# A linear-attention recurrence in two interleaved flows: the distance between the flows, the place of the input shifts, and the engine of the norm's squares

## The chip, the cores and the metric

The kernel runs on one core of one Trainium2 chip. The metric is the device time of one execution in microseconds; the figure for the kernel before is the median of three runs. Engines are named as the profile names them: PE is TensorE (PEld its weight loads), DVE is VectorE, ACT is ScalarE, POOL is GpSimd, SP is the engine that issues the DMAs.

## The reference, cut to what matters

Two transformer blocks over 1024 tokens of width 1024 are computed in float32. The change is in the second block, in its recurrent branch. For 8 heads of 64 columns it computes

```python
f = feat + mu * (prev(feat) - feat)          # token shift, prev: the token before
r, k, v, wd, ad = split(f)
w = exp(-0.6065 * sigmoid(w0 + tanh(wd) @ w_decay_up))
a = sigmoid(a0 + ad @ w_iclr_up)
kk = k * k_k / norm(k * k_k);  k = k * (1 + (a - 1) * k_a)
S = S * w_t + (S @ -kk_t) (kk_t * a_t) + v_t k_t      # one step per token
y_t = S @ r_t
y = (y - mean) * rsqrt(var + eps) * gn_gain + gn_bias   # per head
y = (y + sum(r * k * r_k) * v) * silu(z)
```

Beside it the block has a large input projection, u @ w_in, whose output tiles are the recurrence's inputs (r, k, v in tiles "f", the gate z) and the inputs of the later branches.

## The kernel before, in words

The kernel is written as five programs, one per engine, with semaphores between them; every engine runs its instructions in the order of its program. The recurrence is cut into 16 units: a pair of heads (128 partitions, j = u // 4) by 256 tokens (h = u % 4), each unit in 4 chunks of 64 tokens. Within a chunk the steps are turned into products: gram matrices, the inverse of a triangular matrix by repeated squaring, a plan, and a chain of four small state updates that alone depends on the unit before. Then come the norm over a head, the gain, the bonus and the gate.

Each engine's program holds the same generator `unit(il, u)`, cut by `yield` into turns, with the same number of turns on every engine. The class `Interleave` (L568) runs two flows of units: flow 0 the even ones, flow 1 the odd ones. Each flow has its own buffers (a `Slot`) and its own three PSUM banks. `units_all` (L590) first runs flow 0 alone for OFFSET calls (L565, 15), of which the first is the wait LOAD_US of unit 0; then in every turn one turn of flow 0 and one of flow 1, in this order on every engine. Behind them `fill` (L576) puts dense steps of the input projection: a yield returns planned microseconds, they are added to a credit, and each 0.68 of credit buys one dense step, three 128x128 by 512 products (L1003 to L1005), or, once in nine, a pause where the tile is finished. All products of the projection are done sooner or later; `rest` (L605) does what the units have left over. The line `while il.units < u: yield 0` keeps a unit from its chain until the unit before is at its last chain step. When flow 0 has ended, `late` runs one step in each turn and LATE_STEPS more (10); its steps prepare the other branch's latent inputs.

The turns of a unit on TensorE (function at L1011), numbered from 0: decay and rate (0, L1055), sums of the squared kk (2, L1034), its spread over the head's columns (4, L1042), transposes L1076 and the bonus L1083 (7), grams L1100 and first inverse products L1122 (8 and 9), inverse products L1132 (10 to 15), plan L1204 (16, 17), the chain L1222 to L1226 (18 to 21), the centre L1233 (22), sums of the squares (23, L1034), spread (24, L1042). Turns 1, 3, 5, 6 and the last hold nothing for TensorE.

VectorE (L2420) makes in turns 0, 1 and 3 the shifts of k, r and v by the helper `shifted` (L2409: a difference, L2411, then a multiply-add, L2413), each behind a wait for its load. Its bonus product is L2501 (turn 7), the gram masks L2521 (8 and 9), the copies of inverse products L2538 and L2541 (11 to 15), the chain L2582 and L2590, the centring L2599, the norm's last steps L2606 to L2610, the gate L2614. ScalarE (L1726) has the sigmoids (turn 0, L1746), exponentials (1 and 4, L1751, L1758), transposed copies (7, L1772), inverse copies L1793 (10 and 13), Silu (18, L1821) and the square of the centred output (22, L1830). GpSimd (L2981) raises the sums to the power and spreads them (turns 2 and 23, L2852, L2998), adds identity matrices (L3035), and for the first unit of each pair of heads clears the state (L3059). GpSimd and ScalarE also split the projection's weights into two parts (L2846, L1448).

SP (L3339) issues the three loads of unit u + 2 in turn 7 of unit u (L3326), when unit u no longer needs the buffers, the gate's load in turn 9 and the store of the output in the last turn.

Of the kernel before, what the change touches and what calls it, by code (L numbers as in the profile page):

```python
# [10 lines left out]
ALU = mybir.AluOpType  # L11
# [137 lines left out]
def build(nc, a, out):  # L149
    ctx = ExitStack()  # L150
    with ctx:
# [107 lines left out]
        NU = 16  # L259
# [304 lines left out]

        STAGE_US, NAT_US, GRAM_US, INV_US, PLAN_US, CHAIN_US, NORM_US, LOAD_US, OFFSET = 0.94, 1.1, 0.8, 0.6, 0.7, 0.67, 0.54, 9, 15  # L565
        LANDED, LATE_STEPS = 8, 10

# [101 lines left out]
        def pe_program(e, w):  # L669
# [341 lines left out]
            def unit(il, u):  # L1011
# [223 lines left out]
                yield NORM_US  # L1235
                head_sums(E1, norm_a[u, "yc2"], "gn")
                yield STAGE_US
                head_spread("gn", (norm2_v, (u, "scaled")))
                yield NORM_US
# [192 lines left out]
        def act_program(e, w):  # L1432
# [293 lines left out]
            def unit(il, u):  # L1726
# [97 lines left out]
                for c in range(CU_):  # L1824
                    if c == CU_ - 1:
                        il.units += 1
                    yield CHAIN_US
                w.wait_ge(*norm2_v[u, "yc"])
                w.wait_ge(*inv_v[u, "z2"])
                e.activation(E1[:, :], S.YT[:, :], ACT.Square).then_inc(norm_a.sem, norm_a.up((u, "yc2")))  # L1830
                yield NORM_US
                yield STAGE_US
                yield NORM_US
                yield NORM_US
# [178 lines left out]
        def dve_program(e, w):  # L2013
# [406 lines left out]
            def unit(il, u):  # L2420
# [11 lines left out]

                def loaded(m):
                    w.wait_ge(*d_f[n][m][u])
                    if h == 0:
                        w.wait_ge(*zero_p[u, "previous"])

# [19 lines left out]
                else:  # L2457
                    w.wait_ge(*prep_v["wa", 3])
                loaded(1)
                shifted(S.FK, TM, vec("mu", 4 + j), (u, "k1"))  # L2460
                w.wait_ge(*prep_v[u, "k1"])
# [4 lines left out]
                e.tensor_tensor_scan(CU[:, :], RST[:, 0:TU], SG[:, :], 0.0, ALU.mult, ALU.add).then_inc(*did("cu"))  # L2466
                loaded(0)
                shifted(S.FR, TM, vec("mu", j), (u, "r1"))
                yield STAGE_US
                head_mean("kk", 256 + 64 * n, None, None, 1e-24)  # L2470
                yield STAGE_US
                loaded(2)
                w.wait_ge(*prep_v[u, "r1"])
                shifted(S.FV, TM, vec("mu", 8 + j), (u, "v1"))
                w.wait_ge(*prep_a[u, "e1"])
# [77 lines left out]
                copied("d4", "d4", 0, S.BD[:, :, :])  # L2553
                yield INV_US
                yield INV_US
                w.wait_ge(*inv_mm[u, "z1"])
# [7 lines left out]
                for part, (name, dst, other) in enumerate((("mt", S.MTS[:, :, :], DG[:, :, :]), ("q", S.QSS[:, :, :], AR[:, 1]))):  # L2564
# [3 lines left out]
                    e.tensor_tensor(dst, pv, other, ALU.add).then_inc(plan_v.sem, plan_v.up((u, name)))  # L2568
                yield PLAN_US
                yield PLAN_US  # L2570

                while il.units < u:
                    yield 0
                for c in range(CU_):
                    if not (h == 3 and c == CU_ - 1):
                        w.wait_ge(*chain_mm[u, "state", c])
                        w.wait_ge(*plan_a[u, "g"])
                        if c:
                            w.wait_ge(*chain_mm[u, "y", c - 1])
                        elif u:  # L2580
                            w.wait_ge(*chain_mm[u - 1, "y", CU_ - 1])
                        e.tensor_tensor(S2[:, (c + 1) % 2, :], psum((u, "sp", c))[:, 0:64], S.GS[:, c, :], ALU.add).then_inc(  # L2582
                            chain_v.sem, chain_v.up((u, c)))
                    if c == CU_ - 1:
                        il.units += 1
                        w.wait_ge(*chain_mm[u, "y", CU_ - 1])
                        w.wait_ge(*plan_a[u, "y"])
                        if before >= 0:
                            w.wait_ge(*d_y[n][before])
                        e.tensor_tensor(YT[:, :], psum((u, "yb"))[:, 0:TU], S.YL[:, :, :].rearrange("p c t -> p (c t)"), ALU.add).then_inc(  # L2590
                            chain_v.sem, chain_v.up((u, "y")))
                    yield CHAIN_US

# [4 lines left out]
                w.wait_ge(*chain_v[u, "y"])  # L2598
                e.tensor_tensor(YT[:, :], YT[:, :], psum((u, "center"))[:, 0:TU], ALU.subtract).then_inc(*normal("yc"))  # L2599
                yield NORM_US  # L2600
                head_mean("gn", 288 + 64 * n, 1.0 / 64, 64e-5, None)
                yield STAGE_US
                w.wait_ge(*prep_mm[u, "gn", "spread"])
                w.wait_ge(*norm_a[u, "yc2"])
                w.wait_ge(*norm2_v[u, "yc"])
                e.tensor_tensor(YT[:, :], YT[:, :], psum((u, ("gn", "spread")))[:, 0:TU], ALU.mult).then_inc(*normal("scaled"))  # L2606
# [225 lines left out]
        def pool_program(e, w):  # L2832
# [148 lines left out]
            def unit(il, u):  # L2981
# [73 lines left out]
                if h == 0:  # L3055
                    if u:
                        w.wait_ge(*chain_v[u - 1, CU_ - 2])
                        w.wait_ge(*chain_mm[u - 1, "y", CU_ - 1])
                    e.memset(S2[:, 0, :], 0.0).then_inc(*did("state"))  # L3059
# [6 lines left out]
                yield STAGE_US  # L3066
                yield NORM_US
                yield NORM_US

# [61 lines left out]
        def sp_program(e, w):  # L3131
# [207 lines left out]
            def unit(il, u):  # L3339
# [30 lines left out]
                yield STAGE_US  # L3370
                yield NORM_US
                w.wait_ge(*norm2_v[u, "gated"])
# [159 lines left out]
```

## Time and profile before

| | us |
|---|---|
| median of 3 runs | 1837.92 (1837.25 to 1840.15) |
| the profiled execution's own time | 1836.31 |
| its span, first to last instruction | 1834.5 |
| TensorE busy in the span | 1787.0 (97%) |
| VectorE busy | 912.9 (50%) |
| ScalarE busy | 826.7 (45%) |
| GpSimd busy | 443.8 (24%) |

The profile is of one execution. Busy times of TensorE include ends that are modelled, so a busy TensorE is not one at its peak, and its idle time is what is left behind those ends. A wait row names the waiting line, the line that released it, the total in us, how often and the longest. The share of busy time is a mean over stages with different limits; the stage that is changed has its own window below.

### The profile page before, as it was taken

To read this page: it belongs to the slowest core of one execution; us is meant where nothing else is said; L and a number is where in the kernel's file an instruction comes from. 1 tells how busy PE (TensorE), PEld (TensorE's weight loads), DVE (VectorE), ACT (ScalarE), POOL (GpSimd) and SP (SyncE) were. 2 spreads that over 40 slices of the span, in tenths; PEclk is the share of its full clock that TensorE was granted. 3 is DMA by queue.
4 is the path that set the end of the run, shared out by engine and by line. 5 is a ranking of instruction groups with operands and counts; after the bars stand their busy time and mean duration, and the time that the engine had idled before them with its cause. 6 is when DMAs were issued, how large, how long until landed. Compare 5 with 4: busy or idle time off the path is not lost.

```text
span 1834.5 us, 39079 instructions
## 1 busy us (share of the span) xinstructions
PE 1787.0 (97%) x16429; PEld 1425.6 (78%) x16429; DVE 912.9 (50%) x1992; ACT 826.7 (45%) x1798; POOL 443.8 (24%) x459
## 2 busy tenths in 40 slices
PE   9999999999999999999999999999999999999998
PEld 8997766788887789876776777777777886668887
DVE  5667766333533546024454554555544157775513
ACT  5346666333543534234444444444443256655421
POOL 5650000111111441223232333232323201002221
PEclk9999999999999999999999999999999999999999
DMA  5143310233334232332212222222223220005432
GB/s 195 48 168 94 89 44 1 93 97 118 99 98 141 94 126 84 107 100 79 65 62 62 74 65 63 70 65 65 67 74 102 87 89 13 1 1 195 154 146 92
DMA packets 146007, 159.93 MB, mean 87 GB/s; under 512 B 15092, under 2 KB 123960, under 8 KB 145832
## 3 DMA queue, kind: packets, MB, share of 16 engines
q1 hardware_dynamic: 145800, 157.37, 26.8%
q8 instruction: 130, 2.13, 0.5%
q14 instruction: 45, 0.37, 0.1%
q0 software_dynamic: 32, 0.07, 0.0%
HBM read 110.53 MB, written 52.62 MB: 89 GB/s over the span
## 4 chain that ended last, share of the span: by engine, by line
PE 89%; ACT 5%; DVE 3%; issue 1%; POOL 1%; DMA 1%; DVEq 0%; POOLq 0%; ACTq 0%; SPq 0%
PE ps L1003 9%; PE ps L701 7%; PE ps L1004 7%; PE ps L1005 7%; PE ps L702 7%; PE ps L703 7%; PE ps L1132 4%; PE ps L816 3%; PE ps L795 3%; PE ps L895 3%; PE ps L896 3%; PE ps L897 3%; PE ps L803 3%; PE ps L1321 3%; PE ps L1344 2%; PE ps L1331 2%
## 5 line engine op out<-in xcount | busy, mean ns | idle before, releaser
L2846 POOL TENSOR_TENSOR t<-t,t 128x512 fp32r<-128x512 f32 x183 | 239.5, 1321 | 794.6 <-ACT t L1448 773.7
L1003 PE MATMUL ps<-t,t 128*128 128x512 f32 (+2 forms) x720 | 291.9, 405 | 1.5 <-POOL t L2846 1.5
L701 PE MATMUL ps<-t,t 128*128 128x256 f32 (+2 forms) x872 | 282.2, 324 | 1.7 <-ACT t L1455 1.0
L702 PE MATMUL ps<-t,t 128*128 128x256 f32 (+2 forms) x872 | 276.4, 317 | 0.0
L703 PE MATMUL ps<-t,t 128*128 128x256 f32 (+2 forms) x872 | 276.4, 317 | 0.0
L1005 PE MATMUL ps<-t,t 128*128 128x512 f32 (+2 forms) x720 | 268.4, 373 | 0.0
L1004 PE MATMUL ps<-t,t 128*128 128x512 f32 (+2 forms) x720 | 268.3, 373 | 0.0
L701 PEld LDWEIGHTS ps<-t,t 128*128 128x128 f32 x872 | 165.7, 190 | 18.3 <-issue 6.9
L703 PEld LDWEIGHTS ps<-t,t 128*128 128x128 f32 x872 | 165.7, 190 | 10.4
L702 PEld LDWEIGHTS ps<-t,t 128*128 128x128 f32 x872 | 165.9, 190 | 10.2 <-issue 0.4
L1003 PEld LDWEIGHTS ps<-t,t 128*128 128x128 f32 x720 | 135.8, 189 | 37.4 <-issue 14.7
L1005 PEld LDWEIGHTS ps<-t,t 128*128 128x128 f32 x720 | 135.9, 189 | 25.4
L1004 PEld LDWEIGHTS ps<-t,t 128*128 128x128 f32 x720 | 136.4, 189 | 15.9
L2160 DVE TENSOR_REDUCE t<-ps 128x1 f32<-128x1024 f32 (+7 forms) x128 | 126.4, 988 | 35.5 <-PE ps L795 34.2
L1448 ACT ACTIVATE t<-t 128x512 fp32r<-128x512 f32 x182 | 108.1, 623 | 78.3 <-DMA t<-in_w_out 30.5
L2852 POOL TENSOR_TENSOR t<-t,t 128x1 f32<-128x1 f32 (+3 forms) x68 | 72.3, 1064 | 169.4 <-DVE t L2023 60.2
L1724 ACT ACTIVATE t<-ps 128x512 f32<-128x512 f32 (+2 forms) x90 | 49.4, 549 | 140.9 <-PE ps L1005 140.7
L3035 POOL TENSOR_TENSOR t<-t,t 128x256 f32<-128x256 f32 x64 | 47.0, 734 | 246.1 <-DVE t L2521 121.6
L895 PE MATMUL ps<-t,t 128*128 128x512 f32 x256 | 100.9, 394 | 0.0
L897 PE MATMUL ps<-t,t 128*128 128x512 f32 x256 | 99.7, 390 | 0.0
L896 PE MATMUL ps<-t,t 128*128 128x512 f32 x256 | 99.7, 389 | 0.0
L1132 PEld LDWEIGHTS ps<-t,t 64*64 64x64 f32 x3328 | 62.7, 134 | 41.4 <-issue 19.1
(272 smaller groups left out, 3237.2 us busy)
## 6 DMA issues: line engine op xcount, KB each, us to landing
t<-in_w_in SPq DMA_DIRECT2D x53, 512.0 KB, 5.8
zgate_spill<-t SPq DMA_DIRECT2D x20, 512.0 KB, 3.2
tile_bias<-t SPq DMA_DIRECT2D x16, 576.0 KB
t<-tile_bias SPq DMA_DIRECT2D x8, 1152.0 KB, 5.9
t<-zgate_spill SPq DMA_DIRECT2D x16, 512.0 KB, 4.0
feat_spill<-t SPq DMA_DIRECT2D x13, 512.0 KB, 3.3
tile_bias<-band_bias SPq DMA_DIRECT2D x48, 128.0 KB
t<-values_and_gates SPq DMA_DIRECT2D x96, 64.0 KB
```

The lines of the kernel that those rows point to most:

```text
L701: e.matmul(dst, lh, rh, start=k == 0, stop=False)
L702: e.matmul(dst, lh, rl, start=False, stop=False)
L703: m = e.matmul(dst, ll, rh, start=False, stop=k == n - 1)
L895: e.matmul(dst, AH[:, x, tile128(i)], hi[:, k, :], start=x == 0, stop=False)
L896: e.matmul(dst, AH[:, x, tile128(i)], lo[:, k, :], start=False, stop=False)
L897: m = e.matmul(dst, AL[:, x, tile128(i)], hi[:, k, :], start=False, stop=x == 7)
L1003: e.matmul(dst, lh, rh, start=k == 0, stop=False)
L1004: e.matmul(dst, lh, rl, start=False, stop=False)
L1005: m = e.matmul(dst, ll, rh, start=False, stop=k == 7)
L1132: i = e.matmul(ps[x][to:to + 64, first + width * m:first + width * m + width], lhs[pq, MP * x + m], rhs(pq, MP * x + m), start=True, stop= ...
L2160: e.tensor_reduce(NMX[:, z % 16:z % 16 + 1], src, X, ALU.max, negate=True).then_inc(top.sem, top.up(key or z))
L2846: e.tensor_tensor(WLO[wslot(b)][:, o], WST[:, o], WHI[wslot(b)][:, o].bitcast(F), ALU.subtract).then_inc(w_lo.sem, w_lo.up((b, p)))
```

## The change

- OFFSET goes from 15 to 5, so that flow 1 starts when flow 0 has done its load wait and turns 0 to 3; LATE_STEPS goes from 10 to 20.
- A unit gets a 27th turn: between the sums of the squares and their spread there is one turn more on every engine.
- The shifts of unit u + 2 are made on VectorE in light turns of unit u: v in turn 13, k in turn 17, r in turn 19. Only units 0 and 1 make their own, in turns 0, 1 and 3.
- The squares of the centred output are made by VectorE (a product of YT with itself into E1) right behind the centring, in place of ScalarE's Square.
- The clearing of the state waits for the previous unit's chain product before last, in place of its last one and a VectorE step.

```diff
-        STAGE_US, NAT_US, GRAM_US, INV_US, PLAN_US, CHAIN_US, NORM_US, LOAD_US, OFFSET = 0.94, 1.1, 0.8, 0.6, 0.7, 0.67, 0.54, 9, 15
-        LANDED, LATE_STEPS = 8, 10
+        STAGE_US, NAT_US, GRAM_US, INV_US, PLAN_US, CHAIN_US, NORM_US, LOAD_US, OFFSET = 0.94, 1.1, 0.8, 0.6, 0.7, 0.67, 0.54, 9, 5
+        LANDED, LATE_STEPS = 8, 20
...
@@ pe_program @@
-                head_sums(E1, norm_a[u, "yc2"], "gn")
+                head_sums(E1, norm2_v[u, "yc2"], "gn")
                 yield STAGE_US
+                yield NORM_US
                 head_spread("gn", (norm2_v, (u, "scaled")))
...
@@ act_program @@
-                w.wait_ge(*norm2_v[u, "yc"])
-                w.wait_ge(*inv_v[u, "z2"])
-                e.activation(E1[:, :], S.YT[:, :], ACT.Square).then_inc(norm_a.sem, norm_a.up((u, "yc2")))
...
@@ dve_program @@
+                def shift_input(of, m):
+                    buf, name = ((S.FR, "r1"), (S.FK, "k1"), (S.FV, "v1"))[m]
+                    w.wait_ge(*d_f[n][m][of])
+                    if of % 4 == 0:
+                        w.wait_ge(*zero_p[of, "previous"])
+                    shifted(buf, TM, vec("mu", 4 * m + of // 4), (of, name))
+
+                def shift_next(m):
+                    if u + 2 < NU:
+                        shift_input(u + 2, m)
...
-                loaded(1)
-                shifted(S.FK, TM, vec("mu", 4 + j), (u, "k1"))
+                if before < 0:
+                    shift_input(u, 1)
...
-                loaded(0)
-                shifted(S.FR, TM, vec("mu", j), (u, "r1"))
+                if before < 0:
+                    shift_input(u, 0)
...
-                loaded(2)
-                w.wait_ge(*prep_v[u, "r1"])
-                shifted(S.FV, TM, vec("mu", 8 + j), (u, "v1"))
+                if before < 0:
+                    w.wait_ge(*prep_v[u, "r1"])
+                    shift_input(u, 2)
...
                 copied("d4", "d4", 0, S.BD[:, :, :])
                 yield INV_US
+                shift_next(2)
                 yield INV_US
...
                 yield PLAN_US
+                shift_next(1)
                 yield PLAN_US
...
+                    if c == 1:
+                        shift_next(0)
                     yield CHAIN_US
...
                 e.tensor_tensor(YT[:, :], YT[:, :], psum((u, "center"))[:, 0:TU], ALU.subtract).then_inc(*normal("yc"))
+                w.wait_ge(*norm2_v[u, "yc"])
+                e.tensor_tensor(E1[:, :], YT[:, :], YT[:, :], ALU.mult).then_inc(*normal("yc2"))
                 yield NORM_US
                 head_mean("gn", 288 + 64 * n, 1.0 / 64, 64e-5, None)
                 yield STAGE_US
+                yield NORM_US
...
@@ pool_program @@
-                        w.wait_ge(*chain_v[u - 1, CU_ - 2])
-                        w.wait_ge(*chain_mm[u - 1, "y", CU_ - 1])
+                        w.wait_ge(*chain_mm[u - 1, "y", CU_ - 2])
```

## Rows read from the trace of the kernel before

**Rows 1.** the page's engine table: busy us, share of the span, instructions

```profile
PE 1787.0 (97%) x16429; PEld 1425.6 (78%) x16429; DVE 912.9 (50%) x1992; ACT 826.7 (45%) x1798; POOL 443.8 (24%) x459
```

**Rows 2.** the recurrence by a window: length, then each engine's busy us (x instructions)

```profile
805.00:1415.00 610.00, 588.09 (x8625) 444.32 (x8624) 305.36 (x776) 267.48 (x556) 187.77 (x230) 1.00 0.23 70
```

**Rows 3.** TensorE's waits in that window: waiter <- releaser, us, times, longest

```profile
PE ps L1132 <- ACT t L1793: 8.9, 13, 1.9
PE ps L1083 <- DVE t L2501: 5.4, 8, 1.5
PE ps L1042 <- POOL t L2998: 3.4, 6, 1.4
PE ps L1222 <- POOL t L3059: 2.0, 1, 2.0
PE ps L1122 <- DVE t L2521: 1.3, 2, 1.0
PE ps L1132 <- DVE t L2541: 0.6, 2, 0.3
```

**Rows 4.** timeline of TensorE at the bonus, undelayed and delayed: start, us, line

```profile
824.82 0.60 PE L1076 MATMUL ps<-t,t 128*128 128x128 f32 x4
825.26 0.62 PE L1083 MATMUL ps<-t,t 128*128 128x256 f32 x2
...
1005.59 0.66 PE L1076 MATMUL ps<-t,t 128*128 128x128 f32 x4
1006.68 0.67 PE L1083 MATMUL ps<-t,t 128*128 128x256 f32 x2 [0.44 <-DVE t L2501]
```

**Rows 5.** timeline, ScalarE and TensorE, at one of the L1793 waits

```profile
1171.02 1.28 ACT L1751 ACT_TABLE_LOAD   x1
...
1172.94 1.13 ACT L1793 ACTIVATE t<-ps 128x256 f32<-128x256 f32 x3
...
1174.12 0.90 PE L1132 MATMUL ps<-t,t 64*64 64x64 f32 x32 [1.87 <-ACT t L1793]
```

**Rows 6.** timeline of TensorE at unit 0's spread

```profile
820.15 0.71 PE L1042 MATMUL ps<-t,t 128*128 128x128 f32 x4 [1.42 <-POOL t L2998]
820.62 0.48 PE L1003 MATMUL ps<-t,t 128*128 128x512 f32 x1
```

**Rows 7.** timeline of TensorE between dense and unit products

```profile
1018.21 0.39 PE L1005 MATMUL ps<-t,t 128*128 128x512 f32 x1
1018.52 0.93 PE L1132 MATMUL ps<-t,t 64*64 64x64 f32 x48
1019.38 0.50 PE L1003 MATMUL ps<-t,t 128*128 128x512 f32 x1
1019.72 0.40 PE L1004 MATMUL ps<-t,t 128*128 128x512 f32 x1
1019.96 0.40 PE L1005 MATMUL ps<-t,t 128*128 128x512 f32 x1
```

**Rows 8.** timeline: TensorE's inverse products and VectorE behind them

```profile
977.35 1.30 PE L1132 MATMUL ps<-t,t 64*64 64x64 f32 x48
...
978.72 0.42 DVE L2538 TENSOR_TENSOR t<-ps,t 128x256 f32<-128x256 f32 x1 [1.53 <-PE ps L1132]
...
979.72 0.15 DVE L2441 TENSOR_SCALAR t<-ps 128x4 f32<-128x4 f32 x1
```

**Rows 9.** single lines: L2411, L2501 (ns min/median/max), and the landing of L3326's loads

```profile
L2411 DVE TENSOR_TENSOR t<-t x52: 397/415/1452, 773.7 to 1360.1; 128x256 f32<-128x256 f32 x52
...
L2501 DVE SCALAR_TENSOR_TENSOR t<-t,t,t x16: 468/474/831, 824.6 to 1371.2; 128x256 f32<-128x256 f32 x16
...
DMA to landing us min/median/max: 1.9/2.4/7.3
```

**Rows 10.** groups by line and form in the stage: count, busy us, mean ns

```profile
L2610 DVE TENSOR_TENSOR t<-t,t 128x256 f32<-128x256 f32 x16 | 6.8, 426 | 0.6
...
L2590 DVE TENSOR_TENSOR t<-ps,t 128x256 f32<-128x256 f32 x16 | 6.6, 413 | 1.7 <-PE ps L1226 1.7
```

More of the change, by code:

```diff
@@ L1827, in unit @@
                     yield CHAIN_US
-                w.wait_ge(*norm2_v[u, "yc"])
-                w.wait_ge(*inv_v[u, "z2"])
-                e.activation(E1[:, :], S.YT[:, :], ACT.Square).then_inc(norm_a.sem, norm_a.up((u, "yc2")))
                 yield NORM_US
                 yield STAGE_US
-                yield NORM_US
+                for _ in range(2):
+                    yield NORM_US
                 yield NORM_US
@@ L2431, in did @@
                     return prep_v.sem, prep_v.up((u, name))
[L2433 to L2436, printed above, removed]
+                def shift_input(of, m):
[7 more added lines that the diff above has]
+                        shift_input(u + 2, m)
                 def head_mean(key, c0, mul, add, floor):
@@ L2602, in unit @@
                 yield STAGE_US
+                yield NORM_US
                 w.wait_ge(*prep_mm[u, "gn", "spread"])
-                w.wait_ge(*norm_a[u, "yc2"])
-                w.wait_ge(*norm2_v[u, "yc"])
+                w.wait_ge(*norm2_v[u, "yc2"])
                 e.tensor_tensor(YT[:, :], YT[:, :], psum((u, ("gn", "spread")))[:, 0:TU], ALU.mult).then_inc(*normal("scaled"))
@@ L3066, in unit @@
                 yield STAGE_US
-                yield NORM_US
-                yield NORM_US
+                for _ in range(3):
+                    yield NORM_US
             def late():
@@ L3370, in unit @@
                 yield STAGE_US
-                yield NORM_US
+                for _ in range(2):
+                    yield NORM_US
                 w.wait_ge(*norm2_v[u, "gated"])
```

## The prediction

> **What bounds the kernel now.** I read the page's engine table first: TensorE is busy 1787.0 of 1834.5 us [rows 1]. Only the recurrence is changed, so I cut that stage out by a window. From 805 to 1415 TensorE is busy 588.09 of 610 us, VectorE 305 and ScalarE 267 [rows 2]. TensorE sets the end, and its work stays what it is: the same unit products, the same dense products. What can change is the time in which it waits in this stage, and the price of going to and fro between the small products of a unit and the large dense ones. The 22 us of idle time there are 1.2% of the whole and cap the first.
>
> The waits by releaser say what they are [rows 3]: 8.9 us for ScalarE's copies of the inverse (L1793), 5.4 for VectorE's bonus product (L2501), 3.4 for GpSimd's spread (L2998), 2.0 for GpSimd's clearing of the state (L3059), 1.9 for VectorE's masks and copies; 32 waits, 21.6 us. Idle time begins only behind the modelled end of the product before: at L1083 an undelayed issue comes 0.44 us after the group before it and a delayed one 1.09, so 0.65 is lost where 0.44 counts as idle [rows 4]. I estimate that each of the 32 lost 0.15 more than it shows: 26 us in truth.
>
> **The turns.** Before, a unit has 26 turns, and flow 1 starts after 15 calls of flow 0: 15 + 8 x 26 = 223 turns of 610/223 = 2.7 us. After, 5 + 8 x 27 = 221. I number a unit's turns from 0: 0 decay, 2 sums, 4 spread, 7 transposes and bonus, 8 to 11 grams, 12 to 15 inverse, 16 and 17 plan, 18 to 21 chain, 22 centre, 23 sums, then spread (24 before, 25 after), last the gate. After, flow 1 is at turn p-4 when flow 0 is at p. Unit 1 needs unit 0's state in its turn 18, when unit 0 is at 22, so no turn is lost at that gate.
>
> **Part 1, ScalarE's waits.** The timeline shows one: a table load of 1.28 us and two exponentials of the one flow stand on ScalarE ahead of the other's inverse copies, and TensorE idles 1.87 us [rows 5]. The square, too, holds ScalarE until VectorE has centred. After, the turns with table loads (0, 1) of the unit behind meet turns 4 and 5 of the unit ahead, and those of the unit ahead meet 23 and 24: no inverse copy stands behind them, and the square has left. All 13 waits go: 8.9 + 13 x 0.15 = 10.9 us. The Silu of turn 18 stands behind the copies that turn 14 of the other unit needs, not ahead.
>
> **Part 2, spread and state.** The norm's spread gets a second turn, 2.7 us for a wait of some 0.4. Of the six waits at L1042 unit 0's first stays, 1.42 us [rows 6]: gone 2.0 + 5 x 0.15 = 2.7. The clearing of the state is now released by the chain product before last, and unit u-1's chain is done some 20 turns earlier: gone 2.0 + 0.15 = 2.2. Of VectorE's waits at L1122 and L1132 (1.9 + 4 x 0.15) I take half: 1.2.
>
> **Part 3, the bonus wait.** Flow 1's turn 7 now falls beside flow 0's turn 11. In VectorE's queue flow 0's three copies out of PSUM, which wait for TensorE's products of this same turn, stand ahead of flow 1's bonus product, and TensorE's bonus matmul waits for that. From the start of those 48 products: they end after 0.93 [rows 7]; VectorE starts 0.07 later (977.35 + 1.30 to 978.72) and is at the next operation 1.00 after that [rows 8]; the bonus product takes 0.47 [rows 9]; TensorE resumes 0.05 later, as 1174.12 behind 1172.94 + 1.13 [rows 5]. That is 2.52 us. Without a wait L1083 issues 0.86 [rows 7] + 0.44 [rows 4] = 1.30 after the start. So 1.2 us in each of the eight odd units, 10 us, in place of 5.4 + 8 x 0.15 = 6.6. Bounds: 0.65 each, as the delayed one of [rows 4] (5 us), and 1.6 with the bonus product at its longest, 0.83 [rows 9] (13 us).
>
> **Part 4, the late scaling.** Flow 0's turn 25 (scaled, gained, bonus, 0.43 each by L2610) stands on VectorE ahead of flow 1's last chain step and sum (0.41 for the sum [rows 10], some 0.2 for the step), and the centre of the next turn waits for the sum. From the spread's issue: 0.71 [rows 6] + 0.07 + 1.28 + 0.61 + 0.05 = 2.7 us. TensorE meanwhile has spread and chain, 0.47 [rows 6] + some 0.35, dense steps for 1.1 (the planner's 1.21/0.68 = 1.8 steps, of which 8 in 9 multiply, 0.69 each by [rows 7]) and 0.3 for the change of kind: 2.2. So 0.5 x 8 = 4 us, between 0 and 8.
>
> **Part 5, shifts and squares.** The shifts (two instructions each, 48 pairs as before) move from turns 0, 1 and 3 to turns 13, 17 and 19 of the unit ahead in the same slot. Their loads are still issued in turn 7 and land 2.4 us later, 7.3 at most [rows 9]; turn 13 is 6 x 2.7 = 16 us later. Dense work hides them. In turn 19 the other unit's copy of its turn 15 stands behind a shift of about 1 us and is just covered by two dense steps: 1 us in all. The square on VectorE is a product of two SBUF operands; the nearest row is L2610, 0.43 [rows 10], the ends are L2411's 0.40 and 1.45 [rows 9]. From the centre to the sums it makes 0.62 (two matmuls, as L1083's [rows 4]) + 0.07 + 0.43 + 0.43 + 0.05 = 1.6 us on VectorE, against about 2.1 of chain, dense steps and changes on TensorE: covered by 0.5. SP issues its loads and stores in the order of the turns as before. Unit 1 makes its own shifts beside unit 0's: 2 us once, between 0 and 5.
>
> **Part 6, going to and fro.** Turns 1, 3, 5, 6, 24 and 26 hold no unit product. At the old distance such turns never met; now flow 0's 1, 3 and 5 meet one of flow 1, and three dense groups in 27 turns run into the next. About 218 dense groups become 194. A change of kind costs [rows 7] 0.31 instead of 0.24 going in, 0.34 instead of 0.24 at the first dense product and some 0.15 at the end of the unit's: 0.3, less some 0.15 for unit products that now follow each other. 24 x 0.15 = 3.6 us, between 0 and 8.
>
> **Sum.** Gone: 10.9 + 2.7 + 2.2 + 1.2 + 6.6 + 3.6 = 27. New: 10 + 4 + 1 + 2, and 1 for chance collisions, 18. Net -9 us. The profiled execution took 1836.31, 1.6 less than the median of 1837.92. 1836.3 - 9 = 1827.3, so **1829** as a median.
>
> **Rivals.** *A, VectorE against GpSimd.* L2411, of two SBUF operands, takes 0.42 as a rule and 1.45 at worst, while L2610, late in the unit, means 0.43 [rows 9, 10]. If the squares and the bonus products now fall on GpSimd's work, the squares take 1.0 more, 0.45 beyond their cover (x 16 = 7 us), and the bonus products 0.36 (x 8 = 3): 1829 + 10 = 1839, no change. Against it: L2411's median is near its minimum, so few are long. The Trainium skill ("SBUF — State Buffer", section "SBUF: two separate sides") has GpSimd and a VectorE instruction with two SBUF inputs take one port pair as an exclusive lock, a rule against moving the square off ScalarE; L2411's spread agrees, L2610 shows that the lock need not be met. *B, slower: VectorE's queue in turns 11 to 15.* After the bonus wait, flow 1's masks (four of 0.42) queue behind three leftover products, and flow 0's inverse copies behind masks and shift. If TensorE then waits in turns 13, 14 and 15 as well, 0.65 us each plus 0.15, that is 3 x 0.8 x 8 = 19: 1848. It decides from 13 us of such waits on, 1.6 in each period of 27 turns. For it: VectorE has some 3 us of work in turn 11, more than a turn. Against it: turns 12 to 16 hold about 2 us or less, and TensorE's own wait lengthens turn 11. *C, the change moves the waits and removes none:* 26 us of waits remain under other names, and the fewer changes of kind are lost to new ones: 1838.
>
> **Chances.** Forecast 0.62, its own range 1820 to 1834; A and C together 0.22; B 0.16. A measurement of this kernel tells about 0.2%, 3.7 us, from no change. So faster 0.62, same 0.22, slower 0.16. The low end takes parts 3, 4 and 6 at their better bounds in part; the high end takes in A and C and stops short of B: 1820 to 1842.
>
> **What would show it.** In the waits of the recurrence: L1132 for L1793 nearly gone, L1222 gone, L1042 down to unit 0's; L1083 for L2501 at about 1 us, eight times; L1233 for L2590 new and small. TensorE's idle time in the stage down from 22 to about 15. Wrong if waits at L1122 or L1132 for VectorE of 10 us and more appear (B), or if the new square's mean is over 0.8 (A).

## The result, and the profile after

The changed kernel takes 1818.49 us (median of 4 runs, 1816.98 to 1818.94) against 1838.07 for the kernel before in the same comparison (4 runs, 1837.25 to 1840.15). The ratio is 0.9894, with a 95% interval of 0.9882 to 0.9906: 19.6 us gone, where 9 had been forecast. The direction was right; the time lies 1.5 us below the low end of the range.

The page's engine table of the kernel after, to be read beside [rows 1]: 17 us less of busy time on TensorE, with the same 16429 products. VectorE has 16 instructions more (the squares) and ScalarE 32 fewer (16 squares, 16 table loads).

```profile
PE 1769.9 (97%) x16429; PEld 1424.6 (78%) x16429; DVE 925.1 (51%) x2008; ACT 797.3 (44%) x1766; POOL 450.2 (25%) x459
```

The recurrence by a window of the kernel after, columns as in [rows 2], cut where TensorE has issued 8626 products, one more than in [rows 2]:

```profile
805.00:1397.00 592.00, 570.10 (x8626) 441.84 (x8625) 314.24 (x780) 235.88 (x520) 193.96 (x229) 1.00 0.24 72
```

610 us have become 592. TensorE's busy time fell by 18.0 us, from 588.09 to 570.10, and its idle time did not fall: 21.9 us before, 21.9 after. All of the gain lies in TensorE's own time, for which the prediction had put 3.6 us (its part 6), and none, on balance, in the waits, for which it had put 5.4.

TensorE's waits in that stage after (waiter, releaser, us in all, times, longest). Lines behind L1700 have moved: L1794 is the old L1793, L2506 the bonus product L2501, L2546 the old L2541, L2597 the old L2590, L3009 the old L2998, L3069 the old L3059.

```profile
PE ps L1083 <- DVE t L2506: 10.8, 9, 2.3
PE ps L1042 <- POOL t L3009: 4.1, 3, 1.6
PE ps L1222 <- POOL t L3069: 3.2, 2, 1.6
PE ps L1233 <- DVE t L2597: 1.8, 3, 0.6
PE ps L1204 <- DVE t L2546: 1.0, 2, 0.9
PE ps L1132 <- issue: 0.6, 1, 0.6
PE ps L1034 <- ACT t L1749: 0.4, 2, 0.2
```

Against [rows 3]: the 8.9 us for ScalarE's inverse copies are gone to the last, the bonus wait has doubled as forecast, and the spread and the clearing, which were to go, are there still.

**Where TensorE's own time went.** The next fence is a timeline of TensorE after, in a turn in which both flows use small tiles: flow 0's chain (L1222 to L1226) stands directly beside flow 1's plan (L1204).

```profile
944.20 0.39 PE L1004 MATMUL ps<-t,t 128*128 128x512 f32 x1
944.42 0.40 PE L1005 MATMUL ps<-t,t 128*128 128x512 f32 x1
944.75 0.27 PE L1222 MATMUL ps<-t,t 64*64 64x64 f32 x1
...
944.98 0.22 PE L1226 MATMUL ps<-t,t 64*64 64x64 f32 x1
945.03 1.16 PE L1204 MATMUL ps<-t,t 64*64 64x64 f32 x64
946.12 0.50 PE L1003 MATMUL ps<-t,t 128*128 128x512 f32 x1
946.46 0.39 PE L1004 MATMUL ps<-t,t 128*128 128x512 f32 x1
```

One dense product follows another after 0.22 to 0.23 us. A 64x64 product behind a dense one starts 0.33 after it, and behind a run of them the second dense product comes 0.34 after the first; [rows 7] have 0.31 and 0.34 for the same two. Between the two units' small steps there is next to nothing: L1226 to L1204 in 0.05 us. Now the same view in a later stretch, where a unit's 128-wide products stand among dense ones:

```profile
1391.75 0.39 PE L1005 MATMUL ps<-t,t 128*128 128x512 f32 x1
1391.98 0.61 PE L1042 MATMUL ps<-t,t 128*128 128x128 f32 x4
1392.34 0.47 PE L1003 MATMUL ps<-t,t 128*128 128x512 f32 x1
1392.65 0.39 PE L1004 MATMUL ps<-t,t 128*128 128x512 f32 x1
```

Here the way in costs 0.23 us, no more than between dense products. On the way out the first dense product comes early and the second late: from the first of the four to the second dense product it is 0.67 us, which is 0.11 for each of the four and 0.23 for a dense one, and nothing more. So the price is paid not between a unit and the projection, as the prediction had it, but between 128-wide tiles and 64x64 tiles: once for each run of 64x64 products. (The decay's 64x128 products, L1055, pay as much on the way in, 0.32 us; every kernel has the same 64 of them, and they are not counted here.) A unit has such products in its turns 8 to 21, 14 of them. Two flows at the distance d have one in 14 + d turns of a period, as long as that is less than the period. Before, with d = 14 and 26 turns, that is every turn; after, with d = 4 and 27 turns, it is 18, in each of some eight periods. Counted in the order of TensorE's products, the runs of 64x64 products fell from 209 to 144, and the groups of dense products from 222 to 200.

To see price and wait apart I took the distance from start to start of neighbouring products, over this stage (from the first decay product to the product behind the last dense one). For each pair of neighbouring lines, told apart by what stands ahead of them, the lowest fifth over all kernels is the price, and what a pair takes beyond it is waiting. The limits of this account: a pair that nearly always waits a little has that wait counted as price, and the choice of what stands ahead (the product, the group, its shape) moves the columns of issue and waiting by up to 8 us. The fall of issue time from before to after then lies between 12 and 22 us, where the table has 17. The stage and the two counts do not depend on it. My table, in us:

```
kernel                    median   stage   own issue   waiting   64x64 runs   dense groups
before                    1838.1   658.3   626         32        209          222
after                     1818.5   640.4   609         32        144          200
distance_alone            1839.7   663.8   610         54        142          198
all_but_distance          1845.2   667.4   629         39        216          229
split_fill                1832.6   655.7   628         27        197          302
second_first              1818.7   640.4   609         31        144          200
square_on_scalar          1817.5   641.3   609         33        144          200
shifts_at_home            1822.3   643.8   609         35        144          200
no_27th_turn              1823.6   647.3   609         38        142          198
eight_behind              1824.0   650.6   617         34        175          215
three_behind              1819.5   640.6   611         30        134          212
three_turns_swapped       1807.2   630.1   609         21        144          200
swapped_and_early_clear   1801.7   624.6   608         16        144          200
```

Fitted to before, after and split_fill alone, a run of 64x64 products costs some 0.25 us and a dense group some 0.07. The other lines are the test of that. TensorE's busy time over the same stage needs no prices and goes the same way: 636.4 us before, 618.5 after, 638.2 in all_but_distance, 639.3 in split_fill, 628.5 in eight_behind.

### The profile page after: what moved, and what is told of

Same layout as the page of the kernel before. It is cut to its first block, busy times and chain, and to the rows that moved or that the text cites. A ratio compares the mean times of both kernels' runs of the same rounds, so it can differ in the third digit from the quotient of the medians.

```text
span 1816.4 us, 39010 instructions
## 1 busy us (share of the span) xinstructions
PE 1769.9 (97%) x16429; PEld 1424.6 (78%) x16429; DVE 925.1 (51%) x2008; ACT 797.3 (44%) x1766; POOL 450.2 (25%) x459
## 4 chain that ended last, share of the span: by engine, by line
PE 90%; DVE 3%; ACT 3%; POOL 1%; issue 1%; DMA 1%; DVEq 0%; POOLq 0%; SPq 0%; ACTq 0%
PE ps L1003 9%; PE ps L701 7%; PE ps L1005 7%; PE ps L1004 7%; PE ps L702 7%; PE ps L703 7%; PE ps L1132 4%; PE ps L816 3%; PE ps L795 3%; PE ps L895 3%; PE ps L896 3%; PE ps L897 3%; PE ps L803 3%; PE ps L1322 3%; PE ps L1345 2%; PE ps L1332 2%
## 5 line engine op out<-in xcount | busy, mean ns | idle before, releaser
L2857 POOL TENSOR_TENSOR t<-t,t 128x512 fp32r<-128x512 f32 x183 | 239.6, 1323 | 778.0 <-ACT t L1449 748.5
L2863 POOL TENSOR_TENSOR t<-t,t 128x1 f32<-128x1 f32 (+3 forms) x68 | 73.6, 1083 | 240.0 <-DVE t L2446 112.2
L1574 ACT ACTIVATE t<-ps,t 128x1024 f32<-128x1024 f32 x64 | 71.3, 1114 | 17.6 <-DVE t L2159 17.6
```

The source lines that it names most:

```text
L2857: e.tensor_tensor(WLO[wslot(b)][:, o], WST[:, o], WHI[wslot(b)][:, o].bitcast(F), ALU.subtract).then_inc(w_lo.sem, w_lo.up((b, p)))
```

## The experiments

Two theories stood after the result. T: the gain is TensorE's own issue time, by fewer changes of tile size, and the distance brings it. W: the gain is waits, taken away by the other edits. All ratios are to the kernel before, with the 95% interval.

**distance_alone**: of the whole change only the distance.

```diff
 (against the kernel before)
-        ... LOAD_US, OFFSET = ..., 9, 15
-        LANDED, LATE_STEPS = 8, 10
+        ... LOAD_US, OFFSET = ..., 9, 5
+        LANDED, LATE_STEPS = 8, 20
```

> The kernel before with flow 1 four turns behind (OFFSET 5, LATE_STEPS 20) and nothing else of the change. Theory T (changes between TensorE's 128-wide and 64x64 tiles): by the program's order there are 142 runs of 64x64 products instead of 209, and each run less is worth about 0.35 us, so 23 us less before waits; the waits that the other edits were to cure (spread in one turn, shifts at the head of the unit, square on ScalarE) add 5 to 15, so 1820 to 1830. Rival W (the gain is in the waits, cured by the moved shifts, the moved square and the extra turn): without those edits no gain, 1835 or more.

Measured: 1839.7 us, ratio 1.0011 (1.0001 to 1.002). The total is W's. The window for the same products, and the two largest waits of TensorE in the stage:

```profile
805.00:1420.00 615.00, 575.75 (x8626) 443.15 (x8625) 310.94 (x770) 243.66 (x539) 192.23 (x229) 0.99 0.23 69
```

```profile
PE ps L1083 <- DVE t L2501: 12.9, 11, 1.7
PE ps L1034 <- ACT t L1830: 7.8, 8, 1.6
```

Neither theory was whole. TensorE is busy 12 us less than in [rows 2], and my table has 16 us less of issue time, as T wants. (Part of the distance between the two figures may be clock: this run has three stretches at half clock in the stage, the kernel before has one; last section.) But idle time went from 22 to 39 us, among it eight waits for ScalarE's square (L1830), 7.8 us, that no other kernel has. At the new distance a flow's square falls behind the table load of the other's first turn.

**all_but_distance**: the changed kernel at the old distance.

```diff
 (against the changed kernel)
-        ... LOAD_US, OFFSET = ..., 9, 5
-        LANDED, LATE_STEPS = 8, 20
+        ... LOAD_US, OFFSET = ..., 9, 15
+        LANDED, LATE_STEPS = 8, 10
```

> The changed kernel with the old distance (OFFSET 15, LATE_STEPS 10), all other edits kept. Theory T: 216 runs of 64x64 products, 7 more than before, so 2 us more, and fewer waits than before (the square no longer holds ScalarE, the spread has two turns): 1830 to 1838. Rival W: the moved shifts, the moved square and the extra turn carry the gain, 1825 or less.

Measured: 1845.24 us, ratio 1.0038 (1.0023 to 1.0053), outside both expectations. The window and two of the waits:

```profile
805.00:1424.00 619.00, 590.37 (x8627) 443.13 (x8627) 303.58 (x779) 261.02 (x540) 186.88 (x227) 1.00 0.23 70
```

```profile
PE ps L1132 <- ACT t L1794: 9.5, 13, 1.7
...
PE ps L1132 <- DVE t L2546: 5.8, 10, 1.0
```

W falls: without the distance the other edits gain nothing. TensorE is about as busy as before (590 us against 588), and its idle time is 28.6 us instead of 21.9; the waits for the inverse copies are back, 13 of them as in [rows 3]. So neither the distance alone nor the rest alone gains anything, and together they are 1% faster.

**split_fill**: the changed kernel, with dense steps behind each flow's step and not behind both, so that small steps of the two flows no longer touch.

```diff
-                    steps = [next(f, None) for f in flows]
+                    steps = []
+                    for f in flows:
+                        steps.append(next(f, None))
+                        if f is not flows[-1]:
+                            self.fill(steps[-1] or 0)
+                    last = steps[-1]
...
-                    self.fill(sum(us for us in steps if us is not None) + (0.7 if len(flows) == 1 else 0))
+                    self.fill((last or 0) + (0.7 if len(flows) == 1 else 0))
```

> The changed kernel with the dense steps of a turn put behind each flow's step instead of behind both: the same products, more cover between the two flows' steps. Theory T: 197 runs of 64x64 products instead of 144, 53 x 0.3 to 0.35 = 16 to 18 us more, while the bonus wait (10.8 us at L1083) mostly goes because dense steps stand between the copies' products and the bonus: 1820 to 1828, TensorE's idle time in the recurrence under 12 us. Rival W: fewer waits make it faster, 1810 or less.

Measured: 1832.59 us, ratio 0.997 (0.9958 to 0.9981). The window:

```profile
805.00:1412.00 607.00, 590.66 (x8624) 436.95 (x8623) 319.91 (x780) 236.34 (x520) 191.41 (x229) 1.00 0.23 70
```

The idle time is down to 16 us from 22, and yet the kernel is 14 us slower than the changed one: TensorE is busy 20.6 us longer over the same products, with 197 runs of 64x64 products instead of 144 and 302 dense groups instead of 200. This is the plainest evidence for T: the same edits, fewer waits, another order of the same products, more time. The time is 5 us above the expected range: idle time was to fall under 12 us and fell to 16, and the order cost 19 to 21 us where 16 to 18 were expected.

**eight_behind** and **three_behind**: the changed kernel at other distances (OFFSET 9; OFFSET 4 with LATE_STEPS 21).

```diff
-        ... LOAD_US, OFFSET = ..., 9, 5
+        ... LOAD_US, OFFSET = ..., 9, 9
```

> The changed kernel with flow 1 eight turns behind (OFFSET 9). By the order 175 runs of 64x64 products and 215 dense groups (changed kernel: 144 and 200). Theory: the time of TensorE's own issue in the stage, waits taken out, follows these counts at 0.25 us a run and 0.07 us a group as fitted on before, changed and split fill: 31 x 0.25 + 15 x 0.07 = 9 us more than the changed kernel's, whatever the waits do. Rival (the short distance pays by something that the counts do not hold): own issue time unchanged or off by more than 4 us.

Measured: 1823.98 us, ratio 0.9926 (0.991 to 0.9943). Turns with a small step are now 22 of 27; the runs rose by 31 and the dense groups by 15, which the two fitted prices put at 31 x 0.25 + 15 x 0.07 = 9 us. My table shows 8 (4 to 7 with the other choices), and TensorE's busy time over the stage rose by 10.0, with one stretch at half clock more (last section). So issue time does follow the counts; the size of 9 us is borne out by the table, and less firmly by the other choices.

> The changed kernel with flow 1 three turns behind (OFFSET 4, one late step more). By the order 134 runs and 212 dense groups: own issue time 10 x 0.25 - 12 x 0.07 = 2 us less than the changed kernel's; flow 1's first chain step now meets flow 0's last in one turn and waits for VectorE within it, 0.5 us or more in 8 places: 1815 to 1828.

Measured: 1819.53 us, ratio 0.9903 (0.9888 to 0.9918): ten runs fewer and no gain. The fit gives 10 x 0.25 less 12 x 0.07, some 2 us less of issue time than the changed kernel; the table has 2 us more, which is within what it blurs, and TensorE's busy time is 1.0 us less (617.5 against 618.5 over the stage), while its idle time is 1.2 more. At this distance the sums of the squares wait a little for VectorE in eight places (L1034 for L2610, 5.2 us), which the account may in part book as price. The wait that was expected at the chain (L1222 for L2589) came in all eight places, but with 0.2 us and not 0.5. Why fewer runs gain nothing here stays open. At three turns the rule of fewer runs has in any case ceased to pay.

**no_27th_turn, shifts_at_home, square_on_scalar**: the changed kernel with one of the other edits undone.

```diff
 (no_27th_turn, in each engine's program)
-                yield NORM_US
 (shifts_at_home)
-                if before < 0:
-                    shift_input(u, 1)
+                shift_input(u, 1)
...
-                shift_next(2)
 (square_on_scalar)
-                w.wait_ge(*norm2_v[u, "yc"])
-                e.tensor_tensor(E1[:, :], YT[:, :], YT[:, :], ALU.mult).then_inc(*normal("yc2"))
+                e.activation(E1[:, :], S.YT[:, :], ACT.Square).then_inc(norm_a.sem, norm_a.up((u, "yc2")))
```

> The changed kernel without the extra turn between the sums and the spread (26 turns). Theory: 142 runs; the spread for the norm waits for GpSimd again, some 0.4 us in each of 16 units, 2 to 8 us more: 1820 to 1827. Rival: two turns' worth of order matter more than the wait, 1815 to 1819.

> The changed kernel with all shifts back in turns 0, 1 and 3 of their own unit. Theory: 144 runs as before, and VectorE's load at the head of a unit delays the bonus product and the sums: 4 to 10 us more of waits, 1822 to 1829. Rival: the shifts' place does not matter, 1817 to 1820.

> The changed kernel with the square back on ScalarE, all else kept. Theory now (the short distance takes some 18 us of changes between tile sizes off TensorE, and by itself adds as much in waits, which the other edits take away): the order on TensorE is the changed kernel's, 144 runs of 64x64 products; the wait of the sums for the square, 7.8 us at L1034 with the distance alone, comes back in part: 1822 to 1828. Rival: the square's engine does not matter, 1817 to 1820.

Measured: 1823.58 us without the 27th turn (ratio 0.9928, 0.9913 to 0.9943), 1822.32 with the shifts at home (0.9919, 0.9904 to 0.9933), 1817.51 with the square on ScalarE (0.9891, 0.9874 to 0.9907). So the turn is worth about 5 us, the shifts about 4 (their interval touches that of the changed kernel, 0.9882 to 0.9906, so this one is just beyond the noise), and the square's engine nothing: there the theory missed, and its rival came. Own issue time is 609 us in all three; the differences are waits (+6, +3, +1 in the table). Three of TensorE's waits without the 27th turn:

```profile
PE ps L1042 <- POOL t L3006: 4.6, 6, 1.4
...
PE ps L1222 <- DVE t L2587: 3.0, 4, 1.2
...
PE ps L1225 <- DVE t L2587: 1.3, 2, 0.7
```

The spread (L1042) waits hardly more than in the changed kernel (4.1 us). What the 27th turn takes away is mostly the chain's waits, 4.3 us in six places: without it flow 0's scaling, gain and bonus, three instructions of some 0.4 us each, stand on VectorE ahead of a chain step of flow 1 (L2587), and the next products of the chain wait for that. The kernel distance_alone has the same waits (4.3 us, for L2582).

Why the square does nothing here, when distance_alone had lost 7.8 us on it: with a 27th turn a flow's turn 22 no longer meets the other's turn 0 and its table load. Either edit cures that wait, and the change has both. The release of the clearing was not undone by itself, so its own worth stays open.

**second_first**: the changed kernel with flow 1's turn ahead of flow 0's on every engine, against the bonus wait.

```diff
-                    steps = [next(f, None) for f in flows]
+                    steps = [next(f, None) for f in flows[::-1]][::-1]
```

> The changed kernel with flow 1's step ahead of flow 0's in every turn, on every engine. Both theories: the runs of 64x64 products stay 144, the bonus product no longer stands behind the other unit's copies and the centre's sum no longer behind the other's scaling, so the waits at L1083 and L1233 (12.6 us idle together) go; 1803 to 1810. If instead 1815 or more, new waits of the same size took their place (flow 0's copies behind flow 1's masks), as my rival B of the prediction had it.

Measured: 1818.69 us, ratio 0.9892 (0.9876 to 0.9909). A miss: the same time as the changed kernel. TensorE's largest wait in its stage, and a wait of VectorE:

```profile
PE ps L1083 <- DVE t L2506: 10.3, 7, 3.3
...
DVE t L2491 <- ACT t L1759: 11.3, 7, 1.7
```

The odd units' bonus is all but free (one wait of 0.15 us), and the even units' waits instead, six times. On VectorE their bonus product comes at the end of a row of work that starts late: flow 1's scan stands ahead of it, and the product L2491 behind the scan waits up to 1.71 us for ScalarE's exponential (L1759), a wait that the changed kernel does not have. An order that is good in one turn is bad in another.

**three_turns_swapped** and **swapped_and_early_clear**: flow 1 ahead only in the three turns in which flow 0's step makes flow 1's wait; the second also clears the state in turn 13, ahead of GpSimd's wait for "ft".

```diff
+        SECOND_FIRST = (11, 19, 25)
...
+                turn = OFFSET - 1
                 while flows:
-                    steps = [next(f, None) for f in flows]
+                    steps = [next(f, None) for f in flows[::-1]][::-1] if turn % 27 in SECOND_FIRST else [next(f, None) for f in flows]
+                    turn += 1
...
 (swapped_and_early_clear alone, GpSimd's program)
                 yield INV_US
+                if h == 0:
+                    if u:
+                        w.wait_ge(*chain_mm[u - 1, "y", CU_ - 2])
+                    e.memset(S2[:, 0, :], 0.0).then_inc(*did("state"))
                 w.wait_ge(*inv_a[u, "ft"])
...
-                if h == 0:
-                    if u:
-                        w.wait_ge(*chain_mm[u - 1, "y", CU_ - 2])
-                    e.memset(S2[:, 0, :], 0.0).then_inc(*did("state"))
```

> The changed kernel with flow 1's step first in the turns 11, 19 and 25 of flow 0, the clearing of the state left where it is. Theory: the swap carries 13 to 14 of the 17 us that swap and early clearing took off together, the clearing 3: 1804 to 1806.

> The changed kernel with flow 1's step ahead of flow 0's in the turns 11, 19 and 25 of flow 0 alone, and the clearing of the state moved on GpSimd from turn 18 to turn 13. Theory: order by tile sizes unchanged (144 runs), the waits for the bonus product (some 9 of 10.8 us), for the centre (1.8), at the plan (1.0) and for the clearing (3.2) go, and the hidden part of each, 0.2 us, with them: 1800 to 1807. If these waits only change their names as they did with flow 1 first in every turn: 1815 or more.

Measured: 1807.23 us (ratio 0.9838, 0.9823 to 0.9852) and **1801.69 us** (1801.05 to 1802.79; ratio 0.9808, 0.9793 to 0.9823). The last is the fastest kernel of the study, 36 us ahead of the kernel before and 17 ahead of the changed one. Its window and all its waits in the stage (L1086 is the bonus matmul, L1045 the spread, L1135 the inverse product, L1037 the sums):

```profile
805.00:1381.00 576.00, 565.36 (x8625) 440.22 (x8624) 319.58 (x780) 235.43 (x520) 194.96 (x229) 1.00 0.24 74
```

```profile
PE ps L1086 <- DVE t L2509: 4.4, 3, 2.4
PE ps L1045 <- POOL t L3012: 4.1, 3, 1.7
PE ps L1135 <- DVE t L2549: 1.4, 5, 0.3
PE ps L1037 <- DVE t L2613: 0.4, 2, 0.2
PE ps L1037 <- ACT t L1752: 0.4, 2, 0.2
```

The swap is worth 11.3 us, where 13 to 14 were expected, and the early clearing 5.5, where 3 were. Idle time shows less of either: over the stage it falls by 7.6 and then 3.7 us, among it the bonus waits from 10.8 to 4.4 and the clearing's from 3.2 to none. The table, which goes by starts, has 11 and 5 us of waiting less; with the other choices of what stands ahead of a pair the first is anything from nothing to 10, the second 4 to 6. One reason for the difference can be that idle time begins behind a modelled end, as [rows 4] show; the parts were not measured one by one.

## Why the prediction was right in direction and wrong in size

**The bound: right.** TensorE sets the end before and after. But "its work stays what it is" holds for its products and not for its time: 18 us of 588 depend on the order in which the same products stand. The prediction named that order's price, "going to and fro", beside the waits; it is there that it went wrong (part 6).

**Part 1, ScalarE's waits: right.** L1132 for the inverse copies went from 8.9 us to none, and all_but_distance, which has them back (9.5 us, 13 times), shows that the distance takes them away, and not the moved square.

**Part 2, spread and state: half right.** The norm's spread no longer waits. The extra turn is worth about 5 us (no_27th_turn), against 2.7 put down for the spread, but for another reason: at the new distance it keeps flow 0's scaling out of flow 1's chain. But three waits of the kk spread are left or new, 4.1 us with unit 0's. The timeline of GpSimd and of the spread after shows one:

```profile
1037.53 1.30 POOL L2857 TENSOR_TENSOR t<-t,t 128x512 fp32r<-128x512 f32 x1 [2.88 <-ACT t L1449]
1038.79 1.19 POOL L2863 TENSOR_TENSOR t<-t,t 128x4 f32<-128x4 f32 x1
1040.11 0.40 POOL L3009 COPY t<-t 128x256 f32<-128x256 f32 x1
```

The power (L2863) and the copy for the spread stand behind one piece of the split of the projection's weights (L2857), which had waited 2.88 us for ScalarE. The clearing was to be gone (2.0 us) and grew to 3.2. The same view of GpSimd at one of its two waits, in unit 0, which has no unit before it to wait for:

```profile
863.89 1.26 POOL L2857 TENSOR_TENSOR t<-t,t 128x512 fp32r<-128x512 f32 x1 [0.54 <-ACT t L1449]
865.09 0.15 POOL L3069 MEMSET t<- 128x64 f32 x1
```

The clearing waits in GpSimd's own queue, not for the semaphore that the change moved. Moving it ahead of that queue took 5.5 us off the kernel. The prediction looked at what the semaphore waits for and not at what stands ahead of the instruction on its engine.

**Part 3, the bonus wait: right.** Forecast 10 us, 1.2 in each of the eight odd units, in place of 5.4 shown. The trace has 10.8 in nine: 0.27 in unit 0, six of 1.1 in odd units, and two drawn out to 2.3 and 1.6 us by something that the forecast did not have (last section). One of them by timeline, after:

```profile
1129.74 0.93 PE L1132 MATMUL ps<-t,t 64*64 64x64 f32 x48
...
1130.73 0.42 DVE L2543 TENSOR_TENSOR t<-ps,t 128x256 f32<-128x256 f32 x1 [2.10 <-PE ps L1132]
1131.08 0.75 DVE L2546 COPY t<-ps 128x256 f32<-128x256 f32 x2
...
1131.74 0.48 DVE L2506 SCALAR_TENSOR_TENSOR t<-t,t,t 128x256 f32<-128x256 f32 x1
...
1132.36 0.67 PE L1083 MATMUL ps<-t,t 128*128 128x256 f32 x2 [1.11 <-DVE t L2506]
```

From the start of the 48 products to the bonus matmul it is 2.62 us, forecast 2.52; the order on VectorE is the one foretold.

**Part 4, the late scaling: small, and smaller than forecast.** L1233 for L2597 is 1.8 us in three waits, forecast 4 in eight.

**Part 5, shifts and squares: right in what it counted.** The square (L2610 in the changed kernel; in [rows 10] that number is another instruction) takes 425 ns, as forecast, and its cover held: no product of TensorE waits for it in the stage.

```profile
L2610 DVE TENSOR_TENSOR t<-t 128x256 f32<-128x256 f32 x16 | 6.8, 425 | 0.5
...
L2506 DVE SCALAR_TENSOR_TENSOR t<-t,t,t 128x256 f32<-128x256 f32 x16 | 10.4, 647 | 0.0
```

The wait in the plan (L1204) is 1.0 us, as forecast. What the prediction did not have is the 4 us that the moved shifts bring, as shifts_at_home shows: in their old turns they stand on VectorE ahead of bonus products (13.9 us at L1083 there). The 2 us for unit 1's own shifts do not show: up to unit 1's bonus TensorE waits 1.41 us for unit 0's spread, as before the change (1.42), and 0.27 at unit 0's bonus.

**Part 6, going to and fro: the step that failed.** The number of dense groups was nearly right (24 fewer forecast, 22 counted). But the prediction charged the wrong border. It counted passages between a unit and the projection, and took 0.15 off for unit products that now follow each other. The runs show that a passage between 128-wide tiles and 64x64 tiles costs, whoever's they are, and that from one 64x64 line to the next it is 0.00 to 0.10 us. 65 runs fewer at some 0.25, and 22 dense groups at 0.07, are 18 us where 3.6 were forecast, with 8 as the bound. The prices in [rows 7] were nearly enough to find this: 0.07 going in, 0.15 coming out, 0.10 at the next product, 0.32 for a run, times 65, is 21. That a unit's 128-wide products cost nothing is not in those rows.

**The sum.** The prediction had the parts other than part 6 at a net gain of 5.4 us; by the trace's idle time they came to nothing (21.9 us before and after), and by my table too (32 us of waiting in both). That the two sums agree so closely is chance: the waits in them are not the same ones. It had part 6 at 3.6 and it came to about 18. Two errors of opposite sign, the second larger.

**Rivals.** A, GpSimd against VectorE's two-operand products: not for the square (424, 425 and 428 ns at least, median and most). Other products of two SBUF operands do meet GpSimd, though: the bonus product's mean rose from [rows 9]'s usual 474 ns to 647, because three of the sixteen took 1.37 to 1.40 us. Those three cost TensorE nothing: L1083 has no wait behind any of them. Where the same thing does show in TensorE's waits, on another product ahead of the bonus, is told in the last section. So A's mechanism is real, but what it adds at the bonus is 1.2 and 0.5 us in two waits, and not 10 us in all. B, VectorE's queue in turns 11 to 15: did not come, no wait at L1122 and 0.6 us at L1132, for issue. C, waits moved and none removed: true of the waits, and wrong about the total, since it let the gain from fewer changes be lost.

## What to carry to other kernels

Where TensorE is the bound, count in the order of its products the passages between 128-wide and 64x64 tiles, and lay interleaved flows so that their small-tile steps coincide; that is time which no view of waits shows. An edit of the order may pay only together with edits that take up the waits it makes, so try each part both alone and left out. When a wait is to be removed, read what stands ahead of the instruction on its own engine, and where two flows share in-order queues choose their order for each turn, not once for all.

## What the runs showed of the hardware beyond what was expected

- A run of 64x64 products among 128-wide ones costs some 0.25 us beyond the products themselves, whereas a unit's 128-wide products among the projection's cost nothing extra (four products of L1042 with the way in and out: 0.23 and 0.67 us, as by their own 0.11 each and 0.23 between dense ones). Which property of the tile makes the price stays open.
- A VectorE product of two SBUF operands that begins while GpSimd splits a piece of the weights is held until the piece is done, and ends some 0.15 to 0.3 us behind it. The timeline of VectorE, GpSimd and TensorE after, at the longest of the bonus waits:

```profile
984.17 0.93 PE L1132 MATMUL ps<-t,t 64*64 64x64 f32 x48
...
984.73 1.40 POOL L2857 TENSOR_TENSOR t<-t,t 128x512 fp32r<-128x512 f32 x1
984.93 1.48 DVE L2503 TENSOR_TENSOR t<-t,t 128x256 f32<-128x256 f32 x1
...
986.34 0.41 DVE L2543 TENSOR_TENSOR t<-ps,t 128x256 f32<-128x256 f32 x1
...
987.33 0.47 DVE L2506 SCALAR_TENSOR_TENSOR t<-t,t,t 128x256 f32<-128x256 f32 x1
...
987.95 0.70 PE L1083 MATMUL ps<-t,t 128*128 128x256 f32 x2 [2.26 <-DVE t L2506]
```

L2503 usually takes 0.42 us; here it begins 0.20 after the split's piece (L2857) and ends 0.28 after it, 1.06 late. Flow 0's copies and flow 1's bonus product start 2.17 and 3.16 us behind the start of the 48 products, where it was 0.99 and 2.00 in the turn shown under part 3, and TensorE's wait grows from 1.11 to 2.26 us. At 1204.33 the same L2503 is held by 1.07, but it began earlier in its turn, and the wait grows to 1.59 only. In the recurrence after, VectorE has 21 instructions of over 0.9 us, 17 of them products of two SBUF operands and four with a factor for each partition; each of them began beside a piece of the split that had begun before it. A product that begins first isn't held: 0.06 us ahead of another piece (897.39) the same L2503 takes 0.42. This agrees with the lock that rival A takes from the Trainium skill ("SBUF — State Buffer", section "SBUF: two separate sides"). In the fastest kernel two such waits, 2.4 and 1.7 us, behind products held for 1.48 us in the same way, are nearly all that is left at the bonus (4.4 us); to move the split's pieces away from these turns was not tried.
- That wait of 2.26 us is followed by a lower clock. The window in slices of 1 us after (length, TensorE's busy time, then the other engines, the granted clock third from the end):

```profile
988.00:989.00 1.00, 1.00 (x5) 0.90 (x6) 0.79 (x3) 0.00 (x0) 0.00 (x0) 0.73 0.00 0
989.00:990.00 1.00, 1.00 (x5) 0.90 (x4) 0.11 (x1) 0.46 (x2) 0.00 (x0) 0.50 0.00 0
...
991.00:992.00 1.00, 1.00 (x4) 0.80 (x3) 0.00 (x0) 0.00 (x0) 1.00 (x1) 0.57 0.38 131
```

TensorE did nothing for 2.26 us ahead of L1083; from about 988.5 the granted clock is 0.5, the level of 1.2 GHz, until about 991.9, and in that time a dense product comes every 0.43 us instead of 0.23. The kernel before has one such stretch in this stage too, distance_alone three, and the fastest kernel none, though its longest wait is 2.4 us. The run shifts_at_home has the same wait of 2.26 us at the same product, and no such stretch behind it. A wait can thus cost more than its own length, but need not.
